# A two-block transformer kernel without the multiplications by zero in TensorE's pauses

### What is the reference?

```python
def conformer_conv(xn, pw1_w, pw1_b, dw_w, dw_b, ln_g, ln_b, pw2_w, pw2_b):
    a, g = jnp.split(xn @ pw1_w + pw1_b, 2, axis=-1)
    h = a * jax.nn.sigmoid(g)
    h = depthwise_conv(h, dw_w) + dw_b               # 31 taps
    h = jax.nn.silu(layernorm(h, ln_g, ln_b))        # mean, then variance
    return h @ pw2_w + pw2_b

def first_block(x, mem, ...):
    h = x
    for layer in range(2):
        # layer 0: even mixer; layer 1: conformer_conv; both on rmsnorm(h)
        h = h + mixer(rmsnorm(h, ...))
        h = h + cross_attn(rmsnorm(h, ...), mem, ...)
        # layer 0: swiglu; layer 1: 8 experts, top 2 per token (moe_swiglu)
        h = h + ffn(rmsnorm(h, ...))
    return rmsnorm(h, final_norm)

def second_block(x, c, ...):
    for l in range(2):
        h = rms_norm(x, norm1_g[l]) * (1.0 + sc1) + sh1
        x = x + g1 * mixer_2(h)                      # attention
        h = rms_norm(x, norm2_g[l]) * (1.0 + sc2) + sh2
        x = x + g2 * hier_moe(h, ...)                # 16 experts in 4 groups
    return rms_norm(x, final_g)

out = second_block(first_block(x, mem, ...), c_2, ...)
```

### What was edited?

All 85 multiplications of zeros by zeros in the pauses go, with the function that issues them, and with them the wait for bank 7. Nothing of what the kernel computes changes. (The zeros that other parts multiply to open or close a bank stay.)

```diff
@@ def root_of
             st.fill = fill_turn(freed) if bank is None else fill(bank, freed)
-            st.idle = last_fill[IDLE_BANK]
@@ def means
                 for k in range(n):
-                    if k == n - 2:
-                        busy(conv.idle, 22)
                     pe.wait_ge(ready, k + 1)
                     mm = nc.tensor.matmul(ps[:, 0:T], mean_of[:], x[:, k, :], start=k == 0, stop=k == n - 1)
                 mm.then_inc(bank_full[f.b], 1)
-
-            def busy(idle, n):
-
-                if idle is not None:
-                    pe.wait_ge(*idle.freed)
-                for _ in range(n):
-                    nc.tensor.matmul(PSB[IDLE_BANK], no_bits, zero_row, start=True, stop=True)
@@
-            def pe_mean_squares(st, n=10):
-                if n:
-                    busy(st.idle, n)
+            def pe_mean_squares(st):
                 pe.wait_ge(sum_ready, st.sum + 1)
@@
-            def pe_roots(st):
-                busy(st.idle, 5)
+            def pe_norm(st):
+                pe_mean_squares(st)
                 spread_root(st)
-
-            def pe_norm(st, n=10):
-                pe_mean_squares(st, n)
-                pe_roots(st)
-                busy(st.idle, 4 if st.scaled is not None else 2)
@@ def pe_experts (second block, run twice)
                 count_tokens(r, flat(4, TC, EG), EG)
 
-                busy(st.norm.idle, 7)
                 pe.wait_ge(xtok_ready, r.xtok)
                 pe.wait_ge(gather_ready, r.take + 1)
@@ TensorE's program, first block, layer 1
             means(conv.mean, conv_y, KD, conv_ready)
-            busy(conv.idle, 9)
             pe_norm(conv)
@@
             count_tokens(route1, flat(2, TC, E1), E1)
-            busy(norm_moe.idle, 6)
             pe.wait_ge(xtok_ready, 4)
             gather_tokens(moe1[0])
```

More of the change, by code:

```diff
@@ L499, in stacked_blocks_kernel @@
         turn_at = [0]
-        IDLE_BANK = 7
         def fill_turn(freed=None):
@@ L1436, in raw_unit @@
                 if i == 0:
-                    unit(b, u, f, st.raw, raws(st), lambda: pe_mean_squares(st, 0))
+                    unit(b, u, f, st.raw, raws(st), lambda: pe_mean_squares(st))
                     spread_root(st)
@@ L1665, in pe_memory_kv @@
                 else:
-                    pe_mean_squares(of, 0)
+                    pe_mean_squares(of)
                     pe_token_linear(st.v, st.at, lambda: spread_root(of))
@@ L2076, in pe_experts @@
                 pe_route(r, router2[:, st.l], n, raws(st.norm), x=memT)
-                pe_mean_squares(st.norm, 0)
+                pe_mean_squares(st.norm)
                 tokens_by_row(st.xtok, r, n, memT)
                 count_tokens(r, flat(4, TC, EG), EG)
-                busy(st.norm.idle, 7)
                 pe.wait_ge(xtok_ready, r.xtok)
@@ L2271, in _ @@
                 if i == 1:
-                    pe_mean_squares(norm_mem, 0)
+                    pe_mean_squares(norm_mem)
                 if i == 3:
@@ L2318, in _ @@
             pe_route(route1, router1, E1, raws(norm_moe), x=norm_moe.raw)
-            pe_mean_squares(norm_moe, 0)
+            pe_mean_squares(norm_moe)
             tokens_by_row(xtok_fills, route1, E1, norm_moe.raw)
             count_tokens(route1, flat(2, TC, E1), E1)
-            busy(norm_moe.idle, 6)
             pe.wait_ge(xtok_ready, 4)
@@ L2423, in _ @@
             landed(od2.kc.units[0][0])
-            shifted_unit(od2.norm, 0, raws(od2.norm), lambda: pe_mean_squares(od2.norm, 0))
+            shifted_unit(od2.norm, 0, raws(od2.norm), lambda: pe_mean_squares(od2.norm))
             shifted_unit(od2.norm, 1, None, lambda: spread_root(od2.norm))
@@ L2538, in _ @@
                 mm.then_inc(bank_full[f.b], 1)
-            pe_mean_squares(final2, 0)
+            pe_mean_squares(final2)
         @block_.scalar
```

### What did one profiled run look like?

The page is one execution under the profiler, slowest core; times in us unless marked ns, Lnnn a source line. Parts: engine busy times, 40 slices in busy tenths (PEclk is TensorE's granted clock), DMA queues, the critical chain, the costliest instruction groups (busy, mean ns, idle before and its releaser), DMA issues.

```text
span 2285.7 us, 32606 instructions
## 1 busy us (share of the span) xinstructions
PE 2196.3 (96%) x13800; PEld 1269.4 (56%) x13800; DVE 713.4 (31%) x1596; ACT 371.5 (16%) x791; POOL 1.2 (0%) x9
## 2 busy tenths in 40 slices
PE   7999999999998999999999999999898999989998
PEld 6867888888586333333333333333667435857433
DVE  4585222149766201010110101010343313254212
ACT  2002100010212111011111011110213312143311
POOL 0000000000000000000000000000000000000000
PEclk9999999999999999999999999999999999999999
DMA  9797255384357799999999999999510797910695
GB/s 332 241 369 276 75 217 187 138 286 148 111 211 307 299 388 393 406 406 408 404 409 405 409 404 409 401 409 379 208 51 1 275 408 290 258 63 1 264 409 234
DMA packets 232239, 644.80 MB, mean 282 GB/s; under 512 B 14715, under 2 KB 34705, under 8 KB 232081
## 3 DMA queue, kind: packets, MB, share of 16 engines
q1 hardware_dynamic: 229436, 638.16, 73.9%
q10 hardware_dynamic: 2645, 4.41, 0.6%
HBM read 641.49 MB, written 1.05 MB: 281 GB/s over the span
## 4 chain that ended last, share of the span: by engine, by line
PE 82%; DVE 9%; SPq 3%; DMA 3%; ACT 2%; issue 1%; ACTq 0%; DVEq 0%
PE bank L1777 19%; PE bank L1408 16%; PE bank L1926 10%; PE bank L1700 7%; PE bank L1822 4%; PE bank L1714 3%; DVE att L3453 3%; DVE att L3839 3%; SPq L1303 3%; PE bank L1876 2%; PE bank L1462 2%; DMA ring<-od_moe_down 2%; PE bank L1814 2%; PE bank L1995 1%; PE bank L1945 1%; PE bank L1889 1%
## 5 line engine op out<-in xcount | busy, mean ns | idle before, releaser
L1777 PE MATMUL bank<-ring,xn 128*32 128x512 f32 (+1 forms) x3424 | 443.3, 594 | 0.9 <-DMA ring<-od_moe_gu 0.9
L1408 PE MATMUL bank<-xn,ring 128*128 128x256 f32 x1664 | 369.0, 383 | 5.3 <-DMA ring<-ev_w_in 4.5
L1408 PEld LDWEIGHTS bank<-xn,ring 128*128 128x128 f32 x1664 | 318.9, 192 | 52.0 <-DMA ring<-ev_w_in 4.9
L1777 PEld LDWEIGHTS bank<-ring,xn 128*32 128x32 f32 (+1 forms) x3424 | 131.3, 115 | 287.5 <-issue 286.2
L1926 PE MATMUL bank<-ring,att 128*32 128x512 f32 x1824 | 201.0, 593 | 0.0
L3368 DVE TENSOR_TENSOR sq<-att,bank 32x512 f32<-32x512 f32 (+1 forms) x65 | 44.6, 686 | 389.5 <-ACT att L2718 388.1
L1700 PE MATMUL bank<-xn,ring 128*128 128x256 f32 x640 | 138.9, 379 | 0.0
L1926 PEld LDWEIGHTS bank<-ring,att 128*32 128x32 f32 x1824 | 58.4, 110 | 133.7 <-issue 133.3
L1700 PEld LDWEIGHTS bank<-xn,ring 128*128 128x128 f32 x640 | 121.6, 190 | 16.5
L2718 ACT ACTIVATE att<-bank 64x512 f32<-64x512 f32 (+1 forms) x115 | 67.9, 590 | 348.7 <-PE bank L1777 284.0
L2707 ACT COPY att<-bank 128x384 f32<-128x384 f32 (+1 forms) x72 | 29.1, 438 | 485.4 <-PE bank L1912 330.1
(11 more groups left out here) (430 smaller groups left out, 2148.4 us busy)
## 6 DMA issues: line engine op xcount, KB each, us to landing
ring<-od_moe_gu SPq DMA_DIRECT2D x196, 1024.0 KB, 17.3
ring<-od_moe_down SPq DMA_DIRECT2D x49, 2048.0 KB, 18.9
ring<-ada_w SPq DMA_DIRECT2D x24, 2048.0 KB, 8.3
ring<-moe_w_gate SPq DMA_DIRECT2D x32, 1024.0 KB, 17.7
ring<-moe_w_up SPq DMA_DIRECT2D x32, 1024.0 KB, 17.1
ring<-moe_w_down SPq DMA_DIRECT2D x16, 2048.0 KB, 20.7
z<-od_moe_gu SPq DMA_DIRECT2D x28, 1024.0 KB, 17.0
ring<-ev_w_in SPq DMA_DIRECT2D x10, 2048.0 KB, 20.1
```

Source lines behind the costliest of these rows:

```text
L1408: mm = nc.tensor.matmul(ps[:, c * T:(c + 1) * T], kblk(b)[:, k, u * T + c * P:u * T + (c + 1) * P], x[:, k, :], start=k == 0, stop=k == KD ...
L1777: mm = nc.tensor.matmul(PSB[r.fill.b][j * w:(j + 1) * w, :], xn[:, k, at:at + w], rows_[:, half, c * WBLK:(c + 1) * WBLK], start=k == 0, s ...
```

### How long did it take before?

| | |
|---|---|
| median of 3 runs | 2290.19 us (2286.67 to 2296.28) |
| the profiled execution's own time, span | 2287.36 us, 2285.7 us |
| PE (TensorE matmul) busy | 2196.3 us, 96% of the span |
| DVE (VectorE) busy | 713.4 us, 31% |
| ACT (ScalarE) busy | 371.5 us, 16% |
| mean granted TensorE clock | 0.986 of full speed |
| HBM traffic over the span | 281 GB/s |
| chain that ended last | PE 82%, DVE 9%, DMA and its queue 6%, ACT 2% |

### Faster or slower?

About level: a run takes 0.35% more time than it did.

Without the zeros the kernel takes 2300.62 us (median of 15 runs, 2297.31 to 2304.99), beside 2292.81 us (2286.05 to 2298.35) for the kernel before: a ratio of 1.0035, with a 95% interval of 1.0025 to 1.0045, that is 8.0 us (5.7 to 10.3) of 2292.81.

What follows compares the result with a forecast made beforehand. TensorE, busy nearly throughout, was taken to lose clock speed: 2.1 + 1 + 1.7 + 0.4 + 2.1 + 0.5 = 7.8 us at most; with half the gathers' 4.2 us counted, 5 to 6 us slower, 2295 us, range 2288 to 2301.

Steps and rivals of the forecast that it cites:

- Removing the zeros shortens no wait: Everywhere zeros stood: they end before VectorE or ScalarE releases the real work, so removing them shortens no wait on the path.
- The price of a cold restart, 2.1 us: Long matmul group behind the convolution's norm: starts at 1.2 GHz; 4.2 us there do 2.1 us of full-speed work.
- Perhaps 1 us more: Convolution: the mean's last chunks, the squares and the root run slowly without zeros, costing perhaps 1 us more.
- 3.1: Convolution's share of the forecast: 2.1 us for the cold long group plus perhaps 1 us for the small groups.
- Half of the expert gathers' losses hidden by the streaming weights: Three gathers before the experts: 4.2 us of losses may partly vanish because weights stream in meanwhile; half counted.
- a loss of 1.7 us: Second block, second of two gathers: without zeros, 1.7 us more idle, and it loses 1.7 us.
- That the zeros hold the clock at the gathers: Gathers: zeros hold up the granted clock; without them the first block's loses up to 2.1 us, the second block's 0.4 and 1.7.
- partly cold despite its zeros: Second block's first gather: 10.54 us against 8.85 in the other layer, so removal costs perhaps only 0.4 us more.
- About 0.5: Very first norm: loses about 0.5 us without its zeros.

### Why was the prediction right, and where its sum was not?

**The forecast in short.** It was 2295 us, 2288 to 2301, slower by 5 to 6 us and most likely within half a per cent. Measured were 2300.62 us beside 2292.81, slower by 7.8 us, near the upper end. Of the 5.6 us between 2295 and 2300.62, 2.6 are the kernel before, which stood at 2290.19 us by its first three runs.

**The main cause.** The time was lost to TensorE's clock in the convolution's mean and norm. Without the zeros it falls to 0.50 of full speed, the 1.2 GHz level, in the pause before the mean's last chunks (at 605 to 607 us) and stays there until 622 to 624 us; with them it is 1.00 there. From the mean's first chunks to the end of the long matmul group behind the norm TensorE takes 45.4 us with these zeros, in four traces, and 49.2 to 49.6 us without, in four others: 3.9 to 4.3 us longer. With the convolution's zeros alone put back into the changed kernel the ratio to the kernel before went from 1.0035 to 1.0006 (0.9994 to 1.0019); with them alone taken out of the kernel before it was 1.0027 (1.0014 to 1.0040). That it is the clock and not the program was shown by leaving all 85 matmuls of zeros with their waits but 8 columns wide: 1.0024 (1.0012 to 1.0037), with the same slow stretch. The size is less sure than the cause: by these runs the convolution is worth 6.2 us (3.2 to 9.2) or 6.6, by its traces 4.

**Removing the zeros shortens no wait: right.** The mean's last chunks waited for VectorE either way and started within 0.33 us of the time before.

**The price of a cold restart, 2.1 us: right in size.** The long matmul group behind the norm took 29.72 us in place of 27.87, 1.85 more (30.0 to 30.1 in the three other traces without these zeros). From 618.53 us to about 622.3 us it ran at the low level (a clock of 0.71 over 620 to 624 us is 2.3 us at 0.50 and the rest at 1.00), and half of these 3.8 us is 1.9. The Trainium skill, "TensorE: Matmul & The Clock Gate", section "HAM oscillation — how this bites in real kernels", reckons the penalty in the same way, throttled time times one minus 1.2/2.4; these rows agree.

**"Perhaps 1 us more" for the mean's tail, the squares and the root: this term of the sum was mis-sized; it measured 2.01 us.** These small groups look negligible, but VectorE waits for each of them in turn: the tail went from 1.13 to 2.07 us, the squares from 1.05 to 1.87, the spread of the root from 0.43 to 0.69, and all of it lies on the path. The convolution was thus worth 3.85 us in the pair of traces, where 3.1 had been put down.

**Half of the expert gathers' losses hidden by the streaming weights: wrong in the first block, too timid in the second.** In the first block the routing's counts and the gather took 9.30 us in place of 6.73, and the lag then stayed: 8.87 us when the experts began and 8.81 us when they were done, 858 us later. Streaming hid nothing. In the last layer the prediction had a loss of 1.7 us. The gather did take 10.38 us in place of 8.85. But with the zeros TensorE came to the weights early, waited 2.38 us for them (1.83 in a second trace), the clock was at 0.59 to 0.62 over some 4 us from there, and the first group took 19.07 us. Without the zeros it waited for nothing and needed 17.37 us. From the start of the gather to the end of the first experts this was 2.6 us in favour of the changed kernel. In the first layer of the second block all gathers without wide zeros were slow too (11.5 to 11.7 us, with them 8.85 in three traces and 10.54 in one), and the quick ones were again followed by a wait for weights (0.91 to 2.36 us): up to the end of the experts' first group it came to 35.9 to 39.0 us with the zeros and 37.6 to 37.7 without.

**That the zeros hold the clock at the gathers: taken for granted, and at the first gather not so.** In two kernels that kept the first gather's zeros and left out the convolution's, the clock had fallen ahead of them, during the routing's counts; counts and gather took 9.8 us there, more than the 9.3 without zeros, since six slow zeros (2.72 us) stood in front of the gather. In two traces of the kernel before it did not fall, and they took 6.73. In the changed kernel too the counts were slow, ahead of the place where zeros had stood, so the 2.6 us lost there are not shown to be the change's. At the second block's two gathers the zeros mostly did hold it: the gather was quick in six of eight cases with them and in none of eight without. Taking the zeros of all three gathers out alone gave a ratio of 1.0005 (0.9996 to 1.0014), which is not told from nothing.

**One slow gather, 10.54 us, read as "partly cold despite its zeros" and taken as a property of that layer: an accident of one run.** Of the four traces with zeros there, the other three have it at 8.85 us, like the other layer's, a second trace of the same kernel among them.

**"About 0.5" for the very first norm: not shown.** Up to the first long group the traces with its zeros took 19.4 and 19.5 us, but also 20.5 and 20.6, those without 20.2 to 20.7.

**So the total owes part to luck.** Of the 5 to 6 us counted, 3.1 stood for the convolution, which cost more; the rest stood for the gathers and the first norm, where the runs show no cost clear of noise.

**Two traces differ by more than the change.** The two profiled spans lie 13.4 us apart, the medians 7.8. Much of the pair's difference is falls behind pauses that the change left as they were: the one at 664 us happened in six of eight traces, with the convolution's zeros and without, among them one of a program that is the kernel before up to there; both traces of the kernel before happen to come from runs of 2287 us, in a range from 2286 to 2298. The Trainium skill, on the same page in the section "What's actually happening", says that the activity monitor's measuring runs freely, does not start with the kernel, and makes the number of slow matmuls vary from run to run; these traces agree on the variation, and what makes it no run here shows.

**What stays open.** The only touched place that loses in every trace is the convolution, with 3.9 to 4.3 us, under the interval of 5.7 to 10.3 us for the whole. The runs with only its zeros left out have a median 4.5 us above that of the kernel before, but a ratio that gives 6.2 us. Whether chance in the intervals is all of that, or more falls follow later in a kernel that the removal has shifted, was not settled: only the kernel before has more than one trace. Two things speak for more falls. The fastest of 15 runs of the changed kernel, 2297.31 us, lies 11.3 us above the fastest of the kernel before, the slowest ones 6.6 us apart. And some 3.3 us were lost from 1613 to 1776 us of the kernel before, behind pauses that the change left as they were, in exactly the four traces whose gathers' zeros were out or narrow and in none of the other four; but without the gathers' zeros alone the kernel lost 1.1 us (-0.9 to 3.2) in all, so this can be chance too.

### What carries over to other kernels?

Idle work that keeps TensorE's clock up was worth its place where a pause of several us stood ahead of a chain in which other engines wait for small matmul results one after the other, and where a long matmul group followed; that was one of five places. Where TensorE afterwards waits for weights anyway, or where the clock can fall ahead of it, such work bought nothing that shows here, and at the low clock it stood in the way. A difference of a few us between two traces is not yet the change's: look for it at places that the change did not touch, and compare the same stretch in several traces.

### What was not expected of the hardware?

- The clock fell around quite short pauses: in the changed kernel behind 2.76 us at 666 us (0.58 over 666 to 670 us) and behind 1.69 us at 1731 us (0.58 over 1731 to 1735 us), while pauses of the same length at the same two places left it at 1.00 in the traces of the kernel before.
- Zeros of 8 columns, 22 in 0.69 us of a pause of 5.2 us, did not hold the clock; zeros of 512 columns, 4.91 us of the same pause, did.
- A late TensorE was quicker: a group of 160 matmuls took 19.07 us behind a wait of 1.83 to 2.38 us for weights, with a clock of 0.59 to 0.62 over the first 4 us, and 17.37 us without the wait. That is not the rule for every wait: behind one of 0.91 us, in the layer before, the same group took 17.37 us.
